# Another order of the loads and of the opening stage in a two-layer hybrid decoder trunk

## The edit

- The order of the loads: x, the four weight units, params, bias and final gain, then all pairs of modulation rows. Before, bias and params stand between the halves of x, the first pair of rows stands ahead of the weights, and the final gain comes last. Params, bias and final gain now share one semaphore, and one wait for all three stands ahead of their first use, on ScalarE and on VectorE.
- The copies of c_act on ScalarE stand behind the squares of m=4 and m=6 instead of m=3.
- The diagonal that carries the reciprocal root is formed by VectorE in one operation (norm_scale) instead of four activations on ScalarE.
- The splits of w_lo: VectorE takes units 0 and 3, GpSimd 1 and 2, ahead of its first shift row. Before, VectorE takes 1 and 3, GpSimd 0 and 2, behind its first shift row. ScalarE casts units 2 and 3 before its first shift row is summed.
- The product goes to a ring of four buffers in SBUF instead of one bank of PSUM, and VectorE works on the scale rows two k ahead instead of one. The gain is one scalar_tensor_tensor instead of one tensor_scalar.

```diff
--- before.py
+++ after.py
@@ -168,10 +168,9 @@
         rinv = ps[:, RMS, :]
         c_row = ps[:, 6:8, :].rearrange("p a t -> p (a t)")
         squared = [ps[:, i, :] for i in range(4)]
-        xr = ps[:, STAT, :]
-
-
-        c_in, par_in, fin_in, rope_in, decay_in = sem("c_in"), sem("par_in"), sem("fin_in"), sem("rope_in"), sem("decay_in")
+
+
+        c_in, par_in, rope_in, decay_in = sem("c_in"), sem("par_in"), sem("rope_in"), sem("decay_in")
         x_in = [sem(f"x_in{i}") for i in range(2)]
         sh_in = [sem(f"sh_in{i}") for i in range(KT)]
         sc_in = [sem(f"sc_in{i}") for i in range(KT)]
@@ -244,24 +243,17 @@
 
             sp.dma_start(c_col[:, 0, :], c_cols).then_inc(c_in, 16)
             sp.dma_start(ident[:], identity).then_inc(c_in, 16)
-            def load_x(i):
+            for i in range(2):
                 sp.dma_start(x[:, 4 * i:4 * i + 4, :], xT[4 * i:4 * i + 4, :, :].rearrange("k p t -> p k t")
                              ).then_inc(x_in[i], 16)
-
-            def load_rows(k):
-                sp.dma_start(arena[:, 2 * k, :], ada[2 * k, :, :]).then_inc(sh_in[k], 16)
-                sp.dma_start(arena[:, 2 * k + 1, :], ada[2 * k + 1, :, :]).then_inc(sc_in[k], 16)
-
-            load_x(0)
-            sp.dma_start(bia[:], bias).then_inc(par_in, 16)
-            sp.dma_start(par[:], params).then_inc(par_in, 16)
-            load_x(1)
-            load_rows(0)
             for j in range(SLOTS):
                 sp.dma_start(w_raw[:, j, :], weights[j, :, :]).then_inc(w_in[j], 16)
-            for k in range(1, KT):
-                load_rows(k)
-            sp.dma_start(fin_g[:], final_g).then_inc(fin_in, 16)
+            sp.dma_start(par[:], params).then_inc(par_in, 16)
+            sp.dma_start(bia[:], bias).then_inc(par_in, 16)
+            sp.dma_start(fin_g[:], final_g).then_inc(par_in, 16)
+            for i in range(KT):
+                sp.dma_start(arena[:, 2 * i, :], ada[2 * i, :, :]).then_inc(sh_in[i], 16)
+                sp.dma_start(arena[:, 2 * i + 1, :], ada[2 * i + 1, :, :]).then_inc(sc_in[i], 16)
             sp.wait_ge(w_lo_done, 2 * SLOTS)
 
             with sp.Fori(0, DEPTH) as l:
@@ -638,10 +630,10 @@
                 if m >= 4:
                     act.wait_ge(x_added, max(m - 4, 1))
                 nc.scalar.activation(squared[m % 4] if m else ssum[:], x[:, m, :], ACT.Square).then_inc(x_squared, 1)
-                if m == 3:
-                    for i in range(2):
-                        act.wait_ge(c_ps, i + 1)
-                        nc.scalar.copy(c_act[:, HALVES_D[i]], ps[:, 6 + i, :]).then_inc(c_ready, 1)
+                if m in (4, 6):
+                    i = m // 2 - 2
+                    act.wait_ge(c_ps, i + 1)
+                    nc.scalar.copy(c_act[:, HALVES_D[i]], ps[:, 6 + i, :]).then_inc(c_ready, 1)
 
             def first_split(j):
                 act.wait_ge(w_in[j], 16)
@@ -660,22 +652,16 @@
 
                 act.wait_ge(xr_ready, k + 1)
                 act.wait_ge(sh_ready, k + 1)
-                nc.scalar.activation(h_hi[:, k, :], xr, ACT.Identity, bias=mod[:, 2 * k:2 * k + 1]
+                nc.scalar.activation(h_hi[:, k, :], ring[k % 4], ACT.Identity, bias=mod[:, 2 * k:2 * k + 1]
                                      ).then_inc(xs_hi, 2)
 
-            act.wait_ge(par_in, 32)
             first_split(0)
             first_split(1)
             norm_root(0, 1, TOKEN_TILES)
-            act.wait_ge(norm_r, 1)
-            for t in range(TOKEN_TILES):
-                diag = nc.scalar.activation(ssum[:, t * P:(t + 1) * P], ident[:], ACT.Copy, scale=rstd[:, t:t + 1])
-            diag.then_inc(norm_r, 1)
             first_split(2)
-            first_shift(0)
             first_split(3)
-            first_high(0)
-            for k in range(1, KT):
+            act.wait_ge(par_in, 48)
+            for k in range(KT):
                 first_shift(k)
                 first_high(k)
 
@@ -894,7 +880,6 @@
             def final(half):
 
                 at = HALVES[half]
-                dve.wait_ge(fin_in, 16)
                 dve.wait_ge(rinv_ps, 4 * DEPTH + half)
                 for k in range(KT):
                     nc.vector.scalar_tensor_tensor(out=x[:, k, at], in0=x[:, k, at], scalar=fin_g[:, k:k + 1],
@@ -955,14 +940,13 @@
                                         ).then_inc(c_step, 1)
 
             for m in range(1, KT):
-                if m == 4:
-                    dve.wait_ge(par_in, 32)
-                    nc.vector.tensor_scalar(sc_bias[:], bia[:, 1:2 * KT:2], 1.0, None, ALU.add).then_inc(sc_summed, 1)
                 dve.wait_ge(x_squared, m + 1)
                 if m > 1:
                     dve.wait_ge(x_added, m - 1)
                 nc.vector.tensor_tensor(ssum[:], ssum[:], squared[m % 4], ALU.add
                                         ).then_inc(x_added, 1)
+            dve.wait_ge(par_in, 48)
+            nc.vector.tensor_scalar(sc_bias[:], bia[:, 1:2 * KT:2], 1.0, None, ALU.add).then_inc(sc_summed, 1)
             dve.wait_ge(c_ready, 2)
 
             def first_scale(k):
@@ -975,22 +959,23 @@
             def first_gain(k):
 
                 dve.wait_ge(sc_summed, k + 2)
-                nc.vector.tensor_scalar(gm[:, 0, k:k + 1], sc_sum[:, k:k + 1], sc_bias[:, k:k + 1],
-                                        par[:, C_G1 + k:C_G1 + k + 1], ALU.add, ALU.mult).then_inc(gm_ready, 1)
+                nc.vector.scalar_tensor_tensor(out=gm[:, 0, k:k + 1], in0=sc_sum[:, k:k + 1], scalar=sc_bias[:, k:k + 1],
+                                               in1=par[:, C_G1 + k:C_G1 + k + 1], op0=ALU.add, op1=ALU.mult
+                                               ).then_inc(gm_ready, 1)
 
             def first_product(k):
 
                 if k == 0:
                     dve.wait_ge(rinv_ps, 1)
-                else:
-                    dve.wait_ge(xs_lo, 2 * k)
+                if k >= 4:
+                    dve.wait_ge(xs_lo, 2 * k - 6)
                 dve.wait_ge(gm_ready, k + 1)
-                nc.vector.scalar_tensor_tensor(out=xr, in0=x[:, k, :], scalar=gm[:, 0, k:k + 1],
+                nc.vector.scalar_tensor_tensor(out=ring[k % 4], in0=x[:, k, :], scalar=gm[:, 0, k:k + 1],
                                                in1=rinv, op0=ALU.mult, op1=ALU.mult).then_inc(xr_ready, 1)
 
             def first_low(k):
                 dve.wait_ge(xs_hi, 2 * k + 2)
-                nc.vector.scalar_tensor_tensor(out=h_lo[:, k, :], in0=xr, scalar=mod[:, 2 * k:2 * k + 1],
+                nc.vector.scalar_tensor_tensor(out=h_lo[:, k, :], in0=ring[k % 4], scalar=mod[:, 2 * k:2 * k + 1],
                                                in1=h_hi[:, k, :].bitcast(F32), op0=ALU.add, op1=ALU.subtract
                                                ).then_inc(xs_lo, 2)
 
@@ -1001,21 +986,18 @@
                 nc.vector.tensor_tensor(w_lo[:, j, :], w_raw[:, j, :], w_hi[:, j, :].bitcast(F32), ALU.subtract
                                         ).then_inc(w_lo_done, 1)
 
+            first_split(0)
+            norm_scale(0, 1, TOKEN_TILES)
             first_scale(0)
             first_gain(0)
-            dve.wait_ge(norm_std, 1)
-            nc.vector.reciprocal(rstd[:], std[:]).then_inc(norm_r, 1)
-            first_split(1)
             first_split(3)
-            first_product(0)
             first_scale(1)
             first_gain(1)
-            first_low(0)
-            for k in range(1, KT):
+            for k in range(KT):
                 first_product(k)
-                if k + 1 < KT:
-                    first_scale(k + 1)
-                    first_gain(k + 1)
+                if k + 2 < KT:
+                    first_scale(k + 2)
+                    first_gain(k + 2)
                 first_low(k)
 
             with dve.Fori(0, DEPTH) as l:
@@ -1198,22 +1180,15 @@
             pool.sem_inc(ssum_added, 2)
             pool.sem_inc(rope_done, 2)
 
-            def first_split(j):
+            for j in (1, 2):
                 pool.wait_ge(w_hi_done, j + 1)
                 nc.gpsimd.tensor_tensor(w_lo[:, j, :], w_raw[:, j, :], w_hi[:, j, :].bitcast(F32), ALU.subtract
                                         ).then_inc(w_lo_done, 1)
-
-            def first_shift(k):
+            pool.wait_ge(c_ready, 2)
+            for k in range(KT):
                 pool.wait_ge(sh_in[k], 16)
                 nc.gpsimd.tensor_tensor(arena[:, 2 * k, :], arena[:, 2 * k, :], c_act[:], ALU.mult
                                         ).then_inc(sh_product, 1)
-
-            pool.wait_ge(c_ready, 2)
-            first_shift(0)
-            first_split(0)
-            first_split(2)
-            for k in range(1, KT):
-                first_shift(k)
             pool.wait_ge(rope_in, 16)
             with pool.Fori(0, DEPTH) as l:
                 def current(h, n, roped):
```

## The computation

```python
def reference(x, c, norm1_g, w_in, conv_w, ret_norm_g, w_out, norm2_g,
              w_up, w_down, w_ada, b_ada, final_g):
    b, t, _ = x.shape                       # (1, 512, 1024) float32, DEPTH = 2
    cos, sin = rope_tables(t, RET_HEAD_DIM)
    c_act = jax.nn.silu(c)
    for l in range(DEPTH):
        mod = (c_act @ w_ada[l] + b_ada[l])[:, None, :]
        sh1, sc1, g1, sh2, sc2, g2 = jnp.split(mod, N_MOD, axis=-1)
        h = rms_norm(x, norm1_g[l]) * (1.0 + sc1) + sh1
        proj = h @ w_in[l]                  # 1024 x 3584
        cb, cc, cu, q, k, v, gr = jnp.split(proj, IN_SPLITS, axis=-1)
        y_conv = cb * short_conv(cc * cu, conv_w[l])
        ...                                 # rotary q, k; chunkwise retention of 4 heads; norm
        y_ret = jax.nn.silu(gr) * o
        mix = jnp.concatenate([y_conv, y_ret], axis=-1) @ w_out[l]
        x = x + g1 * mix
        h2 = rms_norm(x, norm2_g[l]) * (1.0 + sc2) + sh2
        x = x + g2 * (jnp.square(jax.nn.relu(h2 @ w_up[l])) @ w_down[l])
    return rms_norm(x, final_g)
```

## Where the time went without the edit

| | |
|---|---|
| time, median of three runs (lowest, highest) | 1189.47 us (1189.14, 1191.99) |
| profiled execution: its time, its span | 1189.14 us, 1187.1 us |
| mean granted TensorE clock | 0.989 |
| busy: TensorE matmul, weight load | 1153.0 us (97%), 974.5 us (82%) |
| busy: VectorE, ScalarE, GpSimd | 657.3 us (55%), 441.6 us (37%), 253.9 us (21%) |
| moved by DMA | 161.75 MB, mean 136 GB/s |
| shares of the chain that ended last | TensorE 92%, VectorE 3%, issue 2%, ScalarE 2%, DMA 1% |

### Profiler output for the unedited kernel

One profiled execution on the slowest core, in us unless ns is written; L12 is line 12 of the kernel. 1 busy time (PEld: TensorE's weight loads), 2 busy tenths in 40 slices (PEclk: granted clock), 3 DMA queues, 4 the chain that ended last, 5 costly groups with the idle time before them and its releaser, 6 DMA issues.

```text
span 1187.1 us, 17268 instructions
## 1 busy us (share of the span) xinstructions
PE 1153.0 (97%) x5690; PEld 974.5 (82%) x5690; DVE 657.3 (55%) x868; ACT 441.6 (37%) x626; POOL 253.9 (21%) x193
## 2 busy tenths in 40 slices
PE   3999999999999999999999999999999999999996
PEld 2887888998888888888997788889988888888886
DVE  6877887577434435443268778776754223333333
ACT  6544444245331224322244544433533122343220
POOL 5385010313110012111115701013211000122110
PEclk7999999999999999999999999999999999999998
DMA  9773334335433533522146433423443222323212
GB/s 354 289 286 140 124 106 142 107 108 177 159 124 115 185 125 124 181 101 94 66 143 245 146 121 120 148 101 99 159 165 116 96 99 88 107 88 106 88 36 73
DMA packets 46910, 161.75 MB, mean 136 GB/s; under 512 B 5520, under 2 KB 7696, under 8 KB 46736
## 3 DMA queue, kind: packets, MB, share of 16 engines
q1 hardware_dynamic: 46864, 161.13, 38.7%
HBM read 159.01 MB, written 2.10 MB: 136 GB/s over the span
## 4 chain that ended last, share of the span: by engine, by line
PE 92%; DVE 3%; issue 2%; ACT 2%; DMA 1%; SPq 0%; DVEq 0%; POOL 0%; ACTq 0%; POOLq 0%
PE ps L315 28%; PE ps L316 28%; PE ps L317 28%; PE ps L491 1%; PE ps L476 1%; PE ps L355 1%; PE ps L357 1%; PE ps L356 1%; DMA w_raw<-weights 1%; DVE w_lo L789 1%; ACT w_hi L577 1%; DVE h_lo L865 0%; DVE ada_raw L800 0%; ACT h_hi L598 0%; PE ps L347 0%
## 5 line engine op out<-in xcount | busy, mean ns | idle before, releaser
L789 DVE TENSOR_TENSOR w_lo<-w_raw,w_hi 128x1024 fp32r<-128x1024 f32 x193 | 252.7, 1311 | 319.9 <-ACT w_hi L577 317.8
L315 PE MATMUL ps<-h_hi,w_hi 128*128 128x512 f32 (+1 forms) x960 | 363.2, 378 | 3.3 <-issue 1.7
L317 PE MATMUL ps<-h_hi,w_lo 128*128 128x512 f32 (+1 forms) x960 | 360.2, 375 | 0.0
L316 PE MATMUL ps<-h_lo,w_hi 128*128 128x512 f32 (+1 forms) x960 | 360.0, 375 | 0.0
L577 ACT CAST w_hi<-w_raw 128x1024 fp32r<-128x1024 f32 x196 | 204.4, 1045 | 243.8 <-PE ps L317 231.0
L315 PEld LDWEIGHTS ps<-h_hi,w_hi 128*128 128x128 f32 x960 | 180.7, 188 | 36.9 <-issue 1.9
L315 PE MATMUL ps<-u_hi,w_hi 128*128 128x512 f32 (+1 forms) x576 | 211.0, 366 | 0.0
L316 PE MATMUL ps<-u_lo,w_hi 128*128 128x512 f32 (+1 forms) x576 | 210.5, 365 | 0.0
L317 PE MATMUL ps<-u_hi,w_lo 128*128 128x512 f32 (+1 forms) x576 | 210.5, 365 | 0.0
L317 PEld LDWEIGHTS ps<-h_hi,w_lo 128*128 128x128 f32 x960 | 180.7, 188 | 32.7
L316 PEld LDWEIGHTS ps<-h_lo,w_hi 128*128 128x128 f32 x960 | 180.8, 188 | 32.1
(11 more groups left out here) (123 smaller groups left out, 1050.6 us busy)
## 6 DMA issues: line engine op xcount, KB each, us to landing
w_raw<-weights SPq DMA_DIRECT2D x200, 512.0 KB, 3.4
ada_raw<-ada SPq DMA_DIRECT2D x80, 512.0 KB, 4.7
arena<-ada SPq DMA_DIRECT2D x16, 512.0 KB, 15.2
x<-xT SPq DMA_DIRECT2D x2, 1024.0 KB, 6.5
outT<-x SPq DMA_DIRECT2D x8, 256.0 KB, 2.3
tab<-tables SPq DMA_DIRECT2D x1, 1024.0 KB, 17.1
tab<-tables SPq DMA_DIRECT2D x1, 512.0 KB, 14.7
ident<-identity SPq DMA_DIRECT2D x1, 64.0 KB, 2.0
```

Source lines behind the costliest of these rows:

```text
L315: nc.tensor.matmul(out, wh, hi, start=first, stop=False, skip_group_check=True)
L316: nc.tensor.matmul(out, wh, lo, start=False, stop=False, skip_group_check=True)
L317: return nc.tensor.matmul(out, wl, hi, start=False, stop=last, skip_group_check=True)
L789: nc.vector.tensor_tensor(w_lo[:, j, :], w_raw[:, j, :], w_hi[:, j, :].bitcast(F32), ALU.subtract).then_inc(w_lo_done, 1)
```

## Forecast, written ahead of the run

The prediction took the first h_lo to bound the start, with TensorE full behind it: h_lo ending near 26.1 instead of 25.66 us, c_act's copies hidden and the SBUF product free, sum +0.5 us, 1190.0 us, range 1188.3 to 1192.6.

## Timing with the edit

New time over old: 1.0082, so slower.

The kernel after the change took 1200.15 us (median of four runs, 1198.64 to 1200.79) against 1189.43 us: 10.7 us more, a ratio of 1.0082 with a 95% interval of 1.0069 to 1.0094. It lies outside the forecast range.

A forecast was written before the change was run, and what follows sets the result against it.

The forecast's parts named there:

- where it acts: Opening stage: the end moves as much as the first h_lo (k=0) moves, unless VectorE later falls behind the full TensorE.
- the params: Opening loads: with the weights ahead of the modulation rows, params and bias land near 16 us; VectorE stands still until then.
- GpSimd's first row product: Opening stage: after splits 1 and 2, about 2.5 us each, GpSimd gives ScalarE row 0 near 23.5 us, just in time.
- the second cast: ScalarE's cast ahead of GpSimd's splits: ends near 16 us, then GpSimd begins.
- the durations on VectorE up to the first h_lo: VectorE from params to first h_lo: splits, diagonal, rows, product and low take 9.3 us, 10 with gaps; end near 26.1 us.
- Holding the product in SBUF instead of PSUM should cost the same: VectorE's loop over k: moving the product from PSUM to SBUF adds no time.
- 2.9 us of VectorE for each k: Behind the first h_lo: VectorE needs near 2.9 us a k with gaps, against about 2.7 us of TensorE.
- its strongest way to the slower side: GpSimd's row products slow product and low by 0.3 us each: period 3.5 us, end 4 us later, 1193.5 us; slower-by-over-0.3% chance 0.12.
- the gain: VectorE's one-column operation with each scale row: counted at 0.27 us beside the row's 1.21 us.

## Afterwards

### Why the prediction was wrong

The forecast was 1190.0 us (1188.3 to 1192.6), a change of less than 0.3%; the kernel took 1200.15 us, 10.7 us more than before.

**The main cause.** In the opening stage, an operation of VectorE with two tensor inputs, both in SBUF, stands still until the operation that GpSimd is running has ended, and GpSimd works almost without a break from 15.1 to 41.8 us, at least 2.34 us at a time. The change puts four operations of VectorE in its way: the gain gets a second tensor input in SBUF (0.27 us before; 1.05, 1.05 and 0.48 us), the product moves from PSUM to SBUF and with it an input of h_lo (0.74; 2.91, 2.94 and 2.93 us), the diagonal comes to VectorE (2.62 us), and the bias row, a tensor_scalar with one tensor input and wholly in SBUF, comes late enough to meet GpSimd (0.17; 1.64 us). With GpSimd's eight shift products left out the kernel took 1191.8 us, 8.4 us less than with them, and every gain and h_lo was short again, with all operands and loads as they were. The Trainium skill, page "SBUF — State Buffer", section "Who interferes with whom", names the two that meet: "A DVE instruction with two SBUF inputs contends with a GpSimd instruction that reads SBUF". The traces agree: h_lo with the same operands took 2.91 us beside GpSimd's row products and 0.75 us without them.

**Right: where it acts.** The prediction said that the end moves with the first h_lo unless VectorE falls behind TensorE later, and that TensorE was full behind it before. Both came: the first h_lo ended late, and VectorE fell behind. The first v matmul moved by 6.45 us (25.81 to 32.26), and TensorE then waited 2.15 us more. Its first matmuls after the pause start 0.43 us apart instead of 0.23, eleven of them instead of six, some 1.0 us. That makes 9.6 of the 9.9 us by which the first cast in the loop is late.

**Right: the params.** It put the arrival of params and bias near 16 us; VectorE's wait ended at 15.87 us. With the load order alone put back the kernel took 1198.9 us, 1.3 us less by the medians, with intervals that overlap.

**Right by luck: GpSimd's first row product.** The prediction had it end near 23.5 us, and it ended at 23.6. But the second cast, which lets GpSimd begin, ended 0.9 us earlier than it had said (15.1 instead of 16 us), and GpSimd's second split took 3.39 us instead of 2.5, because VectorE's split had the first turn.

**Wrong: the durations on VectorE up to the first h_lo.** The sum took each operation's duration from the trace of before, 9.3 us and 10 with gaps, and so the end of the first h_lo at 26.1 us. It ended at 32.12 us. The operations that met GpSimd took 1.5 (bias row), 1.9 (diagonal; about 0.7 us undisturbed, an estimate between the 0.42 us of its half-size calls in the loop and the 1.21 us of a split with twice its columns), 0.8, 0.8 and 0.3 (three gains, 0.22 us undisturbed) and 2.2 us (h_lo) more than undisturbed, 7.5 us together. The rest of the chain from 15.87 to 32.12 us, 16.25 - 7.5 = 8.7 us, was a little shorter than the sum had it.

The trace of the kernel before already held the sign. VectorE's first split there started beside a split of GpSimd and took 1.99 us, where its second took 1.23:

```profile
15.56 2.35 POOL L1203 TENSOR_TENSOR w_lo<-w_raw,w_hi 128x1024 fp32r<-128x1024 f32 x1 [1.28 <-ACT w_hi L648]
...
16.99 1.99 DVE L1001 TENSOR_TENSOR w_lo<-w_raw,w_hi 128x1024 fp32r<-128x1024 f32 x1
```

**Wrong: "Holding the product in SBUF instead of PSUM should cost the same", and with it 2.9 us of VectorE for each k.** The first three k took VectorE about 5.1 us each. h_lo went from 0.74 to 2.9 us. The prediction did name this as its strongest way to the slower side, but sized it at 0.3 us for each operation and 4 us in all, as a slowing. It is a full wait for the end of an operation of 2.34 us. Of the two operations that it named, only h_lo carried the loss: the product itself, with rinv in PSUM, stayed at 0.73 us.

**Missed: the gain.** The prediction priced it at 0.27 us in either form. With the gain alone put back to one tensor input the kernel took 1193.2 us, 6.9 us less; with the product alone put back in PSUM it took 1196.7 us, 3.4 us less by the medians, with intervals that overlap a little; with both 1192.7 us. The parts do not add up, because what counts is the phase against GpSimd. The gain waits for the end of one of GpSimd's operations, GpSimd begins the next, and h_lo, right behind, waits for all of that one: about 5.1 us for a k, where TensorE needs 2.8. Take the gain out of the way and h_lo arrives about when GpSimd's operation ends: 0.8 us, and 2.8 us for a k. Take h_lo out of the way and the gain alone still stands 2.1 us: 4.7 us for a k.

**What is left.** With gain and product put back and the diagonal on ScalarE again, the kernel took 1191.5 us, still 1.7 us over the kernel before by the medians. What differs ahead of the first h_lo is then the late params, the bias row and the order of GpSimd's splits; whether these make up that part, and how it divides among them, was not measured.

### What to carry to other kernels

Before moving an operand of VectorE from PSUM to SBUF, or exchanging a per-partition scalar for a second tensor, look at what GpSimd runs at that time: here each operation with two tensor inputs in SBUF cost up to the remainder of GpSimd's current one, also on a single column. A wait of this kind shows as busy time, not as idle time (VectorE had 11.5 us more of it with one operation more), so compare the least and greatest duration of one line and see whether the long ones end together with GpSimd's. Two such operations in a row can be worse than one, since the first is let in where one operation of GpSimd ends and the second meets the next at its start.

### What the runs showed of the hardware

- A scalar_tensor_tensor on one column (128x1) took 0.22 us beside a silent GpSimd and up to 2.09 us beside a busy one; a tensor_scalar with two scalar operands and the same result took 0.27 us in both cases. The bias row, also a tensor_scalar wholly in SBUF (128x8), took 0.17 us beside a silent GpSimd and 1.64 to 1.72 us beside a busy one. No run takes the difference between the two apart.
- A custom multiply-and-sum with one input in PSUM (128x1024) took 1.18 to 1.22 us throughout, at a DMA share of 1.0 and with GpSimd busy.
- It goes both ways: GpSimd's product of a row took 2.34 us at least and 3.39 us where a split of VectorE had come first. The split took 1.21 us when it started as one of GpSimd's operations ended, and 1.92 us when it started 0.8 us before such an end.
- The granted clock of the profile showed TensorE's slow first matmuls in one kernel and not in the other. Before, it reads 0.50 (1.2 GHz) where the matmuls start 0.43 us apart; after the change they start 0.43 us apart from 32.26 to 37.1 us behind a pause, while the stretch reads 1.00 (2.4 GHz). In that place the distance of the starts is what to read.
